# Norm rows of a hybrid layer: read by DMA for many partitions, or read once and brought onto the partitions by TensorE

## The diff under test

ln_g, norm_a and ln_b are read once, as 12 rows of 128 numbers, turned to 12 columns by one TensorE transpose, and used as weights per partition. The mixing matmul has its operands exchanged, so that its result is features x tokens; the normalized z goes in without gain and shift. The gain is put on u (turned by TensorE before), and shift times the sum of each row of w_sp, plus b_sp (widened by GpSimd and turned by TensorE), is made ahead of it. The squares for the norm of y_a are summed over partitions by 8 small matmuls in place of an accumulating activation. norm_final is read into two partitions, spread by 4 matmuls with a column of ones into PSUM, and copied to SBUF by ScalarE. Of the load semaphores only 48 are kept, and the later loads count on in them. The cut parts of the diff hold the declarations of tiles, columns and semaphores and the issue of the loads with that count.

```diff
...
@@ -152,11 +154,17 @@
         z_act = sq[:, 1, :]
-        ya = sq[0:OWN, 0, :]
+        shift = sq[:, 0, 0:256].rearrange("p (f n) -> p f n", f=4)
+        u_gain = sq[:, 0, 256:512].rearrange("p (f n) -> p f n", f=4)
+        h2_flat = h2[:, :, :, :].rearrange("p j s n -> p (j s n)")
+        u_shift = h2_flat[:, 0:256].rearrange("p (f n) -> p f n", f=4)
+        ya = h2_flat[:, 256:512].rearrange("p (f n) -> p f n", f=4)
+        ya_sq = out_row[:, 256:512].rearrange("p (f n) -> p f n", f=4)
+        b_wide = out_row[0:OWN, :]
         u_act = sq_sum[0:OWN, :]
         near_flat = near[:, :, :].rearrange("p f n -> p (f n)")
         q_row = near_flat[0:OWN, 0:HALF]
-        xb, x2 = ln_g, ln_b
+        xb, x2 = near_flat[:, 0:HALF], sq_sum
         gs = kT[:, :, :].rearrange("p f n -> p (f n)")[:, 0:HALF_FF]
...
@@ -228,7 +240,8 @@
         def wait_landed(eng, kind, i):
-            eng.wait_ge(landed[LOAD_OF[kind, i]], 16)
+            r = LOAD_OF[kind, i]
+            eng.wait_ge(landed[r % LANDED], 16 * (r // LANDED + 1))
...
@@ -289,21 +302,21 @@
                     sp.dma_start(causal[:, :], t["causal"]).then_inc(wsp_landed, 16)
+                if (kind, i) == ("uz", 0):
+                    sp.dma_start(ln_rows[0:4, :], t["ln_g"].rearrange("(f p) -> f p", p=P)).then_inc(rows_landed, 16)
+                    sp.dma_start(ln_rows[4:8, :], t["norm_a"].rearrange("(f p) -> f p", p=P)).then_inc(rows_landed, 16)
+                    sp.dma_start(ln_rows[8:12, :], t["ln_b"].rearrange("(f p) -> f p", p=P)).then_inc(rows_landed, 16)
                 if (kind, i) == ("uz", 3):
-                    sp.dma_start(ln_g[:, :], t["ln_g"].partition_broadcast(P)).then_inc(rows_landed, 16)
                     sp.dma_start(norm_b, t["norm_b"]).then_inc(smalls_landed, 16)
-                    sp.dma_start(b_sp[0:OWN, :], t["b_sp"]).then_inc(smalls_landed, 16)
+                    sp.dma_start(b_sp[0:OWN, :], t["b_sp"]).then_inc(b_sp_landed, 16)
                 if (kind, i) == ("uz", 7):
-                    sp.dma_start(ln_b[:, :], t["ln_b"].partition_broadcast(P)).then_inc(rows_landed, 16)
-                    sp.dma_start(norm_a, t["norm_a"].rearrange("(f p) -> p f", p=P),
-                                 allow_slow_non_contiguous=True).then_inc(smalls_landed, 16)
                     sp.dma_start(gain2, t["norm_ffn"]).then_inc(smalls_landed, 16)
                 if (kind, i) == ("a", 3):
                     for n in range(2):
                         cols_ = slice(n * HALF, (n + 1) * HALF)
                         rows = slice(n * OWN, (n + 1) * OWN)
                         sp.dma_start(x_own[rows, :], t["x_own"][:, cols_]).then_inc(x_own_landed, 16)
-                        sp.dma_start(norm_f[rows, :], t["norm_final"][cols_].partition_broadcast(OWN))\
+                        sp.dma_start(norm_f[n * OWN:n * OWN + 1, :], t["norm_final"][cols_].partition_broadcast(1))\
                           .then_inc(final_landed, 16)
@@ -358,8 +371,9 @@
             pool.tensor_tensor(rs_x, ms_x, half[:, 0:6], ALU.pow).then_inc(rs_x_ready, 1)
-            pool.wait_ge(z_var, 1)
-            pool.tensor_scalar(ms_z, mv_z[:, 1:2], EPS, None, ALU.add).then_inc(z_ms, 1)
+            pool.wait_ge(b_sp_landed, 16)
+            pool.tensor_copy(b_wide.rearrange("p (g d) -> p g d", g=GROUPS),
+                             b_sp[0:OWN, :].unsqueeze(2).broadcast_to([OWN, GROUPS, GD])).then_inc(b_wide_ready, 1)
             pool.wait_ge(z_ms, 1)
@@ -457,8 +471,12 @@
             a.wait_ge(ya_step, 2)
-            a.activation(out_row[0:OWN, :], ya, ACT.Square, accum_out=ss_a[0:OWN]).then_inc(ya_ss, 1)
-
+            a.activation(ya_sq, ya, ACT.Square).then_inc(ya_sq_ready, 1)
+
+            a.wait_ge(final_spread, 1)
+            for q in range(2):
+                a.activation(norm_f[:, q * 256:(q + 1) * 256], ps[:, OUT_BANK[q], 256:512], ACT.Copy)\
+                    .then_inc(final_ready, 1)
             a.wait_ge(x2_ready, 1)
@@ -545,6 +563,7 @@
             dve.tensor_copy(qT[:, :, :], ps[:, 0, 256:512].rearrange("p (f n) -> p f n", f=4)).then_inc(q_ready, 1)
+            dve.tensor_copy(ln_cols, ps[:, 0, 0:12]).then_inc(ln_cols_ready, 1)
             for k in range(4, 7):
@@ -573,46 +592,53 @@
+
+            dve.wait_ge(ln_cols_ready, 1)
+            dve.wait_ge(ln_sums, 1)
+            dve.tensor_tensor(shift, ps[:, 1, 0:256].rearrange("p (f n) -> p f n", f=4),
+                              ln_b.unsqueeze(2).broadcast_to([P, 4, OWN]), ALU.mult).then_inc(shift_step, 1)
+            dve.wait_ge(shift_step, 1)
+            dve.tensor_tensor(shift, ps[:, 1, 256:512].rearrange("p (f n) -> p f n", f=4), shift, ALU.add)\
+               .then_inc(shift_step, 1)
+
             dve.wait_ge(z_gelu, 1)
             dve.bn_stats(st_z, z_act).then_inc(z_stats, 1)
             dve.wait_ge(z_stats, 1)
             dve.bn_aggr(mv_z, st_z).then_inc(z_var, 1)
-            dve.wait_ge(rows_landed, 32)
             dve.wait_ge(z_var, 1)
-            dve.scalar_tensor_tensor(out=z_act, in0=z_act, scalar=mv_z[:, 0:1], in1=ln_g[:, :],
-                                     op0=ALU.subtract, op1=ALU.mult).then_inc(z_step, 1)
+            dve.tensor_scalar(ms_z, mv_z[:, 1:2], EPS, None, ALU.add).then_inc(z_ms, 1)
+            dve.wait_ge(u_turned, 1)
+            dve.wait_ge(shift_step, 2)
+            uT = ps[:, 2, 0:256].rearrange("p (f n) -> p f n", f=4)
+            dve.tensor_tensor(u_gain, uT, ln_g.unsqueeze(2).broadcast_to([P, 4, OWN]), ALU.mult).then_inc(u_step, 1)
+            dve.tensor_tensor(u_shift, uT, shift, ALU.mult).then_inc(u_step, 1)
             dve.wait_ge(z_rs, 1)
-            dve.wait_ge(z_step, 1)
-            dve.scalar_tensor_tensor(out=z_act, in0=z_act, scalar=rs_z, in1=ln_b[:, :],
-                                     op0=ALU.mult, op1=ALU.add).then_inc(z_step, 1)
-
-            dve.wait_ge(smalls_landed, 64)
+            dve.tensor_scalar(z_act, z_act, mv_z[:, 0:1], rs_z, ALU.subtract, ALU.mult).then_inc(z_step, 1)
+
+            dve.wait_ge(smalls_landed, 32)
             dve.wait_ge(pv_done, 1)
             dve.tensor_tensor(ybT[:, :, :], ps[:, 0, 0:256].rearrange("p (f n) -> p f n", f=4),
                               norm_b[:, :].unsqueeze(2).broadcast_to([P, 4, OWN]), ALU.mult).then_inc(yb_ready, 1)
             dve.wait_ge(mixed, 1)
-            dve.tensor_tensor(ya.rearrange("p (g d) -> p g d", g=GROUPS),
-                              ps[0:OWN, 1, :].rearrange("p (g d) -> p g d", g=GROUPS),
-                              b_sp[0:OWN, :].unsqueeze(2).broadcast_to([OWN, GROUPS, GD]), ALU.add)\
+            dve.wait_ge(u_step, 2)
+            dve.tensor_tensor(ya, ps[:, 1, 0:256].rearrange("p (f n) -> p f n", f=4), u_gain, ALU.mult)\
                .then_inc(ya_step, 1)
-            dve.wait_ge(u_gelu, 1)
             dve.wait_ge(ya_step, 1)
-            dve.tensor_tensor(ya, ya, u_act, ALU.mult).then_inc(ya_step, 1)
-            dve.wait_ge(ya_turned, 1)
-            dve.tensor_tensor(yaT[:, :, :], ps[:, 3, 0:256].rearrange("p (f n) -> p f n", f=4),
-                              norm_a[:, :].unsqueeze(2).broadcast_to([P, 4, OWN]), ALU.mult).then_inc(yaT_ready, 1)
+            dve.tensor_tensor(ya, ya, u_shift, ALU.add).then_inc(ya_step, 1)
+            dve.wait_ge(ya_step, 2)
+            dve.tensor_tensor(yaT[:, :, :], ya, norm_a.unsqueeze(2).broadcast_to([P, 4, OWN]), ALU.mult)\
+               .then_inc(yaT_ready, 1)
             for n in range(2):
                 dve.wait_ge(ss_ab_done, n + 1)
-                dve.tensor_scalar(ms_ab[:, n:n + 1], (ps[:, 3, 500:501], ps[:, 1, 0:1])[n], 1.0 / HALF, EPS, ALU.mult, ALU.add)\
+                dve.tensor_scalar(ms_ab[:, n:n + 1], ps[:, 3, 500 + n:501 + n], 1.0 / HALF, EPS, ALU.mult, ALU.add)\
                    .then_inc(ms_ab_ready, 1)
             dve.wait_ge(rs_ab_ready, 2)
             dve.wait_ge(x_own_landed, 32)
             dve.wait_ge(w_used, USED["b", 3])
-            dve.wait_ge(z_step, 2)
             dve.scalar_tensor_tensor(out=xb[:, :], in0=ps[:, 0, :], scalar=rs_ab[:, 0:1], in1=x_own[:, :],
@@ -635,7 +661,7 @@
-            dve.wait_ge(final_landed, 32)
+            dve.wait_ge(final_ready, 2)
             dve.wait_ge(ss_2_ready, 1)
@@ -757,10 +783,23 @@
                                     ident[0:OWN, 0:OWN])
-            last.then_inc(q_turned, 1)
+            pe.wait_ge(rows_landed, 48)
+            pe.transpose(ps[:, 0, 0:12], ln_rows[:, :], ident[0:12, 0:12]).then_inc(q_turned, 1)
             positions(2)
             scores(0)
             scores(1)
+
+
+            pe.wait_ge(wsp_masked, 1)
+            pe.wait_ge(k_ready, PAIRS)
+            for g in range(GROUPS):
+                pe.matmul(ps[g % 2 * OWN:(g % 2 + 1) * OWN, 1, g // 2 * OWN:(g // 2 + 1) * OWN], ones[:, 0:GD],
+                          w_sp[:, g, :], start=True, stop=True)
+            pe.wait_ge(b_wide_ready, 1)
+            for f in range(4):
```

(75 more changed lines are left out.)

## The program it belongs to

```python
def layer_norm(x, g, b):
    mu = jnp.mean(xf, axis=-1, keepdims=True)
    var = jnp.mean(jnp.square(xf - mu), axis=-1, keepdims=True)
    return (xf - mu) * lax.rsqrt(var + EPS) * g + b
...
def chunked_gmlp(u, z, ln_g, ln_b, w_spatial, b_spatial):
    u = jax.nn.gelu(u)
    z = layer_norm(jax.nn.gelu(z), ln_g, ln_b)
    z = z.reshape(B, n_ch, GMLP_CHUNK, GMLP_GROUPS, GMLP_GROUP_DIM)
    w = w_spatial.astype(z.dtype) * causal
    s = jnp.einsum('gts,bcsgd->bctgd', w, z) + b_spatial.T.astype(z.dtype)[:, :, None]
    return u * s.reshape(B, S, D_GMLP)
...
    for l in range(DEPTH):
        h = rms_norm(x, norm_mix[l])
        proj = h @ w_in[l]
        q, k, v, u, z = jnp.split(proj, [D_MOBA, 2 * D_MOBA, 3 * D_MOBA, 3 * D_MOBA + D_GMLP], axis=-1)
        y_b = moba_attention(q.reshape(shp), k.reshape(shp), v.reshape(shp), rel_bias)
        y_a = chunked_gmlp(u, z, gmlp_ln_g[l], gmlp_ln_b[l], w_spatial[l], b_spatial[l])
        y = jnp.concatenate([rms_norm(y_b, out_norm_b[l]), rms_norm(y_a, out_norm_a[l])], axis=-1)
        x = x + y @ w_out[l]
        h = rms_norm(x, norm_ffn[l])
        x = x + (jax.nn.silu(h @ w_gate[l]) * (h @ w_up[l])) @ w_down[l]
    return rms_norm(x, norm_final)
```

## The kernel as it stood

| | before |
|---|---|
| time, median of 3 runs | 187.19 us (185.62 to 187.71) |
| time of the profiled execution | 185.49 us |
| its span on the slowest core (core 7) | 183.7 us (cores: 178.4 to 183.7) |
| TensorE matmuls busy | 149.4 us, 81% |
| VectorE, ScalarE, GpSimd busy | 47.3, 43.7, 31.0 us |
| DMA moved | 53.58 MB, mean 292 GB/s |
| DMA packets | 14070, of them 2627 under 512 B |
| first gate matmul starts | 93.89 us |
| last down matmuls start | 176.25 us |
| ln_g, ln_b, norm_a issued | 29.9, 37.2, 38.7 us |
| norm_final issued, two halves | 57.2 and 58.5 us; median 16.0 us to landing |
| the sync queue waits for a free place in the ring | 36.9 us on L837, 18.7 us on L798 |

### Its profile

One profiled execution on the slowest core, in us unless ns is written; L12 is line 12 of the kernel. 1 busy time (PEld: TensorE's weight loads), 2 busy tenths in 40 slices (PEclk: granted clock), 3 DMA queues, 4 the chain that ended last, 5 costly groups with the idle time before them and its releaser, 6 DMA issues.

```text
span 183.7 us, 2115 instructions; the slowest of 8 cores (178.4 to 183.7 us)
## 1 busy us (share of the span) xinstructions
PE 149.4 (81%) x827; PEld 86.3 (47%) x827; DVE 47.3 (26%) x89; ACT 43.7 (24%) x73; POOL 31.0 (17%) x50
## 2 busy tenths in 40 slices
PE   0499999999999999399889999596560798986780
PEld 0278888888883346286244333121110235644440
DVE  1552445653414478632320000000000031000011
ACT  2534323444337145934010000000000121110010
POOL 3421357994420000110201000000000000000001
PEclk9999999999999999969999999979999579999999
DMA  5759999997999999999999999999999999999602
GB/s 128 223 157 241 306 315 346 329 338 157 325 199 272 305 301 253 353 376 304 326 316 340 348 343 353 338 346 330 326 345 331 348 342 329 317 343 363 277 19 57
DMA packets 14070, 53.58 MB, mean 292 GB/s; under 512 B 2627, under 2 KB 3180, under 8 KB 12012
## 3 DMA queue, kind: packets, MB, share of 16 engines
q1 hardware_dynamic: 13744, 53.28, 90.8%
q10 hardware_dynamic: 316, 0.17, 0.3%
HBM read 53.17 MB, written 0.27 MB: 291 GB/s over the span
## 4 chain that ended last, share of the span: by engine, by line
issue 46%; PE 41%; DVE 4%; DMA 3%; ACT 2%; ACTq 0%; POOLq 0%; POOL 0%
PE ps L656 8%; PE ps L658 8%; PE ps L657 8%; PE ps L798 4%; PE ps L717 4%; DMA bias<-in_rel_hot 3%; PE ps L782 2%; PE ps L837 1%; DVE bias L554 1%; PE ps L675 1%; DVE w_lo L524 1%; PE ps L678 1%; PE ps L681 1%; ACT L450 1%; PE ps L727 1%
## 5 line engine op out<-in xcount | busy, mean ns | idle before, releaser
L837 PE MATMUL ps<-land,h 128*64 128x512 f32 (+1 forms) x192 | 44.1, 613 | 13.1 <-DMA land<-in_w_up 10.5
L837 PEld LDWEIGHTS ps<-land,h 128*64 128x64 f32 x192 | 14.3, 148 | 41.9 <-issue 30.8
L881 PE MATMUL ps<-land,bias 128*64 128x256 f32 x176 | 20.8, 383 | 4.6 <-DMA land<-in_w_down 3.9
L881 PEld LDWEIGHTS ps<-land,bias 128*64 128x64 f32 x176 | 12.1, 137 | 12.4 <-DMA land<-in_w_down 5.0
L635 DVE SCALAR_TENSOR_TENSOR v<-ps,small,kT 128x512 f32<-128x512 f32 (+1 forms) x3 | 2.1, 706 | 53.0 <-PE ps L837 53.0
L468 ACT ACTIVATE kT<-ps,small 128x512 f32<-128x512 f32 (+1 forms) x3 | 2.0, 651 | 56.2 <-PE ps L837 56.2
L373 POOL TENSOR_TENSOR small<-small 128x1 f32<-128x1 f32 x1 | 0.5, 548 | 81.8 <-DVE small L646 81.8
L656 PE MATMUL ps<-w_hi,h 128*128 128x512 f32 x32 | 12.6, 392 | 0.0
L658 PE MATMUL ps<-w_hi,h 128*128 128x512 f32 x32 | 12.5, 390 | 0.0
L657 PE MATMUL ps<-w_lo,h 128*128 128x512 f32 x32 | 12.5, 390 | 0.0
L333 POOL CAST hz<-h 128x128 fp32r<-128x128 f32 x16 | 10.0, 651 | 13.9 <-DVE h L496 13.9
(11 more groups left out here) (129 smaller groups left out, 181.4 us busy)
## 6 DMA issues: line engine op xcount, KB each, us to landing
land<-in_w_gate SPq DMA_DIRECT2D x8, 1408.0 KB, 27.9
land<-in_w_up SPq DMA_DIRECT2D x8, 1408.0 KB, 28.1
land<-in_w_down SPq DMA_DIRECT2D x11, 1024.0 KB, 23.5
land<-in_w_in SPq DMA_DIRECT2D x19, 512.0 KB, 13.0
land<-in_w_out SPq DMA_DIRECT2D x8, 512.0 KB, 16.8
land<-in_xT SPq DMA_DIRECT2D x8, 256.0 KB, 6.2
land<-in_w_in SPq DMA_DIRECT2D x2, 256.0 KB, 4.6
near<-rel_by_distance SPq DMA_DIRECT2D x4, 96.0 KB, 7.2
```

What stands on the lines that cost most here:

```text
L837: last = pe.matmul(ps[s * OWN:(s + 1) * OWN, bank + j, 0:n], h2[:, k % 4, k // 4, :], raw(kind, k)[:, s * HALF_FF + c0:s * HALF_FF + c0 + ...
L881: last = pe.matmul(ps[n * OWN:(n + 1) * OWN, OUT_BANK[q], 0:256], actT[:, c, s * OWN:(s + 1) * OWN], raw("d", c)[:, at:at + 256], start=Fa ...
```

## Measured

The edit saved 3.9% of the run time.

| | before | after |
|---|---|---|
| time, measured side by side | 186.41 us (184.94 to 187.71) | 178.81 us (178.48 to 179.77) |
| ratio after to before, 95% interval | | 0.961 (0.956 to 0.966) |
| span of the profiled execution, slowest core | 183.7 us | 176.7 us |
| spans of the eight cores | 178.4 to 183.7 | 173.9 to 176.7 |
| DMA moved, packets | 53.58 MB, 14070 | 52.81 MB, 13123 |

The kernel became 3.9% faster. Two rows of the table place the gain: from the slowest core before (core 7) to the slowest after (core 0) the feed-forward starts 0.5 us earlier, its last matmuls 6.9 us earlier. In the mean of all eight cores the first gate matmul starts at 92.8 us before and at 93.6 after, 0.8 us later, and the last down matmuls start at 174.0 and 168.5. So the chain of work up to the gate did not become shorter; what moved is when the weights arrive behind it.

The account below looks back on a forecast made before the run. The prediction took DMA, streaming weights, to set the end, not TensorE. Hollows 3.5 us, bytes no longer read 2.3 us and the dip perhaps 0.5 us sum to 6.3 us, giving 181.0 us, range 178.0 to 185.0.

Parts of the forecast that it names:

- The hollows: Stream at 42 to 46 and 52 to 56 us, lacking 4.7 us; 3.5 us counted for the layer-norm rows.
- DMA and not TensorE bounds the kernel behind the change: Feed-forward: gate/up and down matmuls idle 13.1 and 3.9 us for weights that stream without a break.
- 3.5 beyond 1.6 of bytes: Layer-norm rows: 3.5 us for slowed stream, besides their bytes, counted within 2.3 us for all 768 KB no longer read.
- The dip from 68 to 74 us: Stream falls to 248 GB/s, ending as the final norm's row lands; perhaps 0.5 us to gain.
- The sum: Whole gain in the DMA stream: 3.5 us hollows, 2.3 us bytes, perhaps 0.5 us dip, together 6.3 us.
- the new matmuls, transposes and vector operations: Before the output projection: under 3 us added, absorbed by 17 us of TensorE waiting behind it.
- the queue would stay filled: Loads at 80 to 94 us: w_up takes 28.1 us to land, so the queue stays filled though 6 us ahead.
- The strongest way to the other side: Hollows from small vectors and contention; TensorE's chain delays the ring 2.3 us; time about 187.5 us (within 1%: 0.11).

## Review

### Why the prediction was right

The main cause of the measured gain is the DMA stream, which sets the end of this kernel and no longer reads one 2 KB row again and again for 64 or 128 partitions. With all the old reads put back next to the unchanged new chain of work, the kernel took 0.998 (0.993 to 1.003) of the time of before, and with the new reads under the old chain of work it took 0.966 (0.956 to 0.977), against 0.961 (0.956 to 0.966) for the changed kernel. A share of up to 1.3 us for the new chain by itself is not excluded by the first of these intervals. The largest share is that of the two layer-norm rows: put back alone they cost 5.1 us of 7.3. The hollows named below are the stretches of the kernel before from 42 to 46 and from 52 to 56 us, in which core 7 drew 143 and 130 GB/s and not 336.

Point by point:

- That DMA and not TensorE bounds the kernel behind the change held. In the mean of the eight cores the first gate matmul starts 0.8 us later (93.6 for 92.8 us), the last down matmuls start 5.5 us earlier (168.5 for 174.0). In a profiled execution of the old chain with the new reads the cores at a granted clock of 0.88 ended at 174.9 to 176.7 us, the two at 0.96 at 173.6 and 176.1.
- That the hollows belong in the main to the layer-norm rows, and in part to small vectors that stay, held. Putting back these two reads alone cost 5.1 us, as much as the prediction counted for them (3.5 beyond 1.6 of bytes), and took the mean of the eight cores from 42 to 56 us from 309 GB/s to 265 (266 before). Putting back the same bytes as 128 different rows left it at 307. In the changed kernel three cores still drew only 221 to 234 GB/s from 42 to 46 us. The split is less sure than the sum: the different rows cost 2.9 us (1.4 to 4.4), not 1.6, so that reading one row again and again accounts for 2.2 us of the 5.1 by the times, and not for 3.5. That 5.1 met 5.1 is in part chance.
- The dip from 68 to 74 us, put down to the final norm's row, was rightly placed and sized too small, at 0.5 us. With this read alone put back a dip appeared from 56 to 68 us, where the read landed in that run, on all eight cores (279 to 310 GB/s for 328 to 342). In the kernel before, the stream lacked 0.58 MB between 56 and 74 us in the mean of the cores (304 GB/s for 336 in the changed kernel; 333 with only the layer-norm rows back), 1.7 us, and 0.86 MB or 2.6 us on core 7. Put back alone the read cost 1.9 us (0.3 to 3.5) with its 0.8 us of bytes.
- The sum was 6.3 us; the side-by-side runs gave 7.6 (186.41 to 178.81), or 7.3 by the ratio, so it is about 1 us short. With the two layer-norm rows back 2.2 us of gain are left (1.3 to 3.0), where the sum had 1.3: what fell short is the term of the dip, by the rates above. The prediction had no term for the read of norm_a by elements; put back alone it cost 1.3 us, with an interval (-0.7 to 3.2) that doesn't settle it. The single costs, 5.1, 1.3 and 1.9, add up to 8.3, more than the 6.9 us that all of them cost together, so they are known to about a microsecond.
- That the new matmuls, transposes and vector operations, put at under 3 us, would be absorbed held. The gate matmuls start 0.8 us later in the mean of the cores, and 2.4 us later than before (95.2 for 92.8, not all of it surely the chain's) with the new chain and all the old reads, where the time stayed that of before. The idle time before the feed-forward's matmuls on the slowest core, 17.7 us (17 of it waiting for weights), became 13.9.
- That the queue would stay filled though it is 6 us ahead held. From 80 to 150 us core 7 moved 338 GB/s at a full share (336 before), and a w_up load took 20.9 us from issue to landing there instead of 28.1.
- The strongest way to the other side, hollows from the small vectors and from contention, fell: the small vectors norm_b, b_sp and norm_ffn are still read in the changed kernel, and all its cores drew 323 to 331 GB/s from 34 to 80 us, where they had drawn 285 to 317.

One thing was right by luck: the sum was read from one core, in one execution. The hollows are less deep on others (core 5 of the kernel before drew 317 GB/s and ended at 178.8 us), and in the 26 executions of the kernel before that ran beside the experiments each of the cores 2 to 7 was the slowest at some time. Core 7, for which the 6.3 us were counted, won 9.8 us of span, so for it the sum was 3.5 us short; another core became the slowest, and so the time fell by less than that. The two misses cancel for the most part.

### What to carry to other kernels

Where one DMA stream sets the end, sum what the stream lacks over its whole length, not only where an engine waits: on core 7 nearly 5 us were lost from 42 to 56 us, where TensorE was busy without a gap, and were paid 60 us and more later as waits for the feed-forward's weights. A row wanted on 128 partitions is read once and spread on chip, or the layout turned so that it is a weight per partition; a few small matmuls in front of 17 us of waiting cost nothing here, though the gate matmuls began 0.8 us later. Lay the landing times of small transfers beside the GB/s of short windows, on more than one core, and price a read by the stream's rate during it rather than by its bytes.

### What was not expected of the hardware

- With 128 reads of the same 2 KB core 7 drew 86 GB/s over four microseconds at a DMA share of 0.90, so the engines count as busy while little moves. The same number of packets and bytes from 128 different rows gave 344 GB/s and 1.01 in the same window, and from 42 to 56 us the mean of the eight cores was 265 against 307. What in the path to memory makes the reads of one row slow, and whether it needs all eight cores reading at once, was not tried.
- The cost differs by core at the same program: with the two rows back the eight cores drew from 293 to 324 GB/s between 34 and 80 us, without them 323 to 331. In three traces with these reads (the kernel before, the two rows back, all reads back) the two cores with the lowest rates in this stretch are among the three that ended last, and which core it is changes from one execution to the next. The time is that of the slowest, so such reads cost more than the mean of the cores shows: the mean span fell by 5.6 us with the change, the slowest core's by 7.0.
